# Score matmuls of the prompt attention units ordered over both halves of the contracted rows

**Trace summary.** How to read it: one execution, slowest core, us unless ns; L and a number is a source line. 1 busy time by engine, 2 the same in 40 slices (tenths; PEclk the granted TensorE clock), 3 DMA queues, 4 the chain that set the end, 5 groups by cost and what they waited for, 6 DMA issues and landing times.

```text
span 1576.6 us, 24617 instructions; the slowest of 8 cores (1566.4 to 1576.6 us)
## 1 busy us (share of the span) xinstructions
PE 1491.0 (95%) x9106; PEld 792.9 (50%) x9180; DVE 554.1 (35%) x1126; ACT 325.4 (21%) x749; POOL 61.9 (4%) x70
## 2 busy tenths in 40 slices
PE   4999988988699999999999999999999999999997
PEld 2544545555344456654446654445664445665443
DVE  3622667666284652221212222112222122221217
ACT  3623212222344441110001110001110001111222
POOL 1010000000000000000000000000000000000000
PEclk9999999999799999999999999999999999999998
DMA  9885563642952335475355335434633453354336
GB/s 222 183 127 60 87 102 73 125 83 65 287 147 54 54 54 104 73 139 92 79 82 80 54 54 92 69 54 61 95 60 54 68 93 54 54 80 81 54 54 240
DMA packets 113845, 147.51 MB, mean 94 GB/s; under 512 B 4289, under 2 KB 94145, under 8 KB 111841
## 3 DMA queue, kind: packets, MB, share of 16 engines
q0 software_dynamic: 94544, 93.95, 39.7%
q1 hardware_dynamic: 19186, 51.98, 10.6%
HBM read 215.61 MB, written 15.99 MB: 147 GB/s over the span
## 4 chain that ended last, share of the span: by engine, by line
PE 87%; DMA 3%; DVE 3%; issue 2%; SPq 2%; ACT 2%; DVEq 0%; POOL 0%; ACTq 0%; POOLq 0%
PE pb L588 32%; PE pb L605 31%; PE pb L571 7%; PE pb L382 6%; PE pb L421 3%; PE pb L409 3%; SPq L1246 2%; DMA MT<-UT 2%; ACT Pb L738 1%; DMA W<-w_in 1%; PE sc L465 1%; PE pb L447 1%; PE pb L361 1%; PE sc L361 1%; DMA xs<-xin 0%
## 5 line engine op out<-in xcount | busy, mean ns | idle before, releaser
L588 PE MATMUL pb<-xT,W 128*128 128x384 bf16 x3072 | 500.2, 326 | 0.1
L605 PE MATMUL pb<-W,AT 128*128 128x512 bf16 x2256 | 494.8, 379 | 2.5
L588 PEld LDWEIGHTS pb<-xT,W 128*128 128x128 bf16 x3072 | 300.4, 98 | 198.8 <-issue 0.2
L605 PEld LDWEIGHTS pb<-W,AT 128*128 128x128 bf16 x2304 | 225.4, 98 | 271.4
L824 ACT ACTIVATE rtmp<-pb 128x384 f32<-128x384 f32 x192 | 94.1, 490 | 774.2 <-PE pb L588 774.2
L1163 DVE TENSOR_TENSOR AT<-rtmp 128x384 bf16<-128x384 f32 x192 | 107.1, 558 | 391.1 <-ACT rtmp L824 391.1
L1174 DVE TENSOR_TENSOR h<-h,pb 128x512 f32<-128x512 f32 x144 | 99.1, 688 | 377.1 <-PE pb L605 377.1
L382 PE MATMUL pb<-W,xT 128*128 128x512 bf16 x436 | 103.3, 389 | 1.8 <-DMA W<-w_in 1.1
L409 PE MATMUL pb<-xT,W 128*128 128x384 bf16 (+1 forms) x384 | 73.2, 347 | 0.9 <-ACT QT L709 0.9
L667 ACT ACTIVATE sqscr<-h 128x512 bf16<-128x512 f32 x72 | 45.3, 629 | 121.0 <-DVE h L1174 84.7
L382 PEld LDWEIGHTS pb<-W,xT 128*128 128x128 bf16 x448 | 43.6, 100 | 50.6 <-issue 6.7
(11 more groups left out here) (140 smaller groups left out, 789.7 us busy)
## 6 DMA issues: line engine op xcount, KB each, us to landing
W<-w_up POOLq DMA_DIRECT2D x16, 2048.0 KB, 15.6
W<-w_down POOLq DMA_DIRECT2D x16, 2048.0 KB, 15.0
MT<-UT SPq DMA_DIRECT2D x128, 104.0 KB, 2.3
xs<-xin SPq DMA_DIRECT2D x10, 1024.0 KB, 7.3
W<-w_in POOLq DMA_DIRECT2D x8, 1024.0 KB, 19.7
W<-w_out POOLq DMA_DIRECT2D x4, 2048.0 KB, 14.8
y<-h SPq DMA_DIRECT2D x8, 1024.0 KB, 4.7
h<-xin SPq DMA_DIRECT2D x3, 2304.0 KB, 16.6
```

What stands on the lines that cost most here:

```text
L588: ins = e.matmul(PB[n % 4][:, 0:384], W[tile % 2][:, kc, fc * 128:(fc + 1) * 128], xT2[:, kc, tg * 384:(tg + 1) * 384], start=(kc == 0), s ...
L605: ins = e.matmul(PB[6 + k][:], AT[:, c, (b - 1) * 128:b * 128], W[tile % 2][:, c, :], start=(c == 0), stop=(c == 15))
```

**Timings so far.**

| what | value |
|---|---|
| time, median of 3 runs | 1577.49 us (1576.99 to 1577.62) |
| the profiled execution's own time | 1578.1 us |
| its span, slowest core (the eight: 1566.4 to 1576.6) | 1576.6 us |
| PE, DVE, ACT busy | 95%, 35%, 21% of the span |
| middle stage, 183 to 420 us: PE, DVE, ACT busy; granted clock | 194.7, 150.3, 51.3 us of 237; 0.93 |
| chain that ended last | PE 87%, DMA 3%, DVE 3%, SPq 2%, ACT 2% |
| of it: MT transfers; their issue (SPq L1246) | 2%; 2% |

**Computes.**

```python
# swa_prompt: 16 query heads, 4 key heads (4 query heads to each), head size 64, blocks of 128 rows
s = einsum('bnqkgd,bnskd->bnkgqs', qb, kk) * HEAD_DIM ** -0.5   # a block sees itself and the block before it
p = sink_probs(s, mask, sink)      # exp(s - m) / (sum + exp(sink - m)), m = max(row max, sink)
o = einsum('bnkgqs,bnskd->bnqkgd', p, vv)
# the outputs of all heads, beside those of a convolution branch, then go through w_out and an MLP
```

**Patch.** A prompt unit becomes two query heads of each of the two key heads of a pair (`jp`), instead of four query heads of one key head. The four score matmuls alternate between rows 0 to 63 and rows 64 to 127; consecutive ones write to different halves of `S4`. The sinks, the values and the place of the output are taken to match. The four sample units (`qbk` 9) are as before.

```diff
-        units = [(qbk, kvh) for qbk in [9] + list(range(1, 9)) for kvh in range(4)]
+        units = [(9, kvh) for kvh in range(4)] + \
+            [(qbk, jp, ip) for qbk in range(1, 9) for jp in range(2) for ip in range(2)]
...
         def pe_scores(e, a):
...
-            for i in range(4):
-                q_i = QT[h0:h0 + 64, jp, qbk - 1, i * 128:(i + 1) * 128]
-                out = PB[4 + i // 2][:, (i % 2) * 256:(i % 2) * 256 + 256]
-                if qbk < 9:
-                    ins = e.matmul(out, q_i, KT[h0:h0 + 64, jp, (qbk - 1) * 128:(qbk + 1) * 128], start=True, stop=True)
...
+            if qbk < 9:
+                _, jp, ip = units[a]
+                for i in range(2):
+                    for x in range(2):
+                        r = slice(64 * x, 64 * x + 64)
+                        ins = e.matmul(S4[:, 2 * x + i, :], QT[r, jp, qbk - 1, (2 * ip + i) * 128:(2 * ip + i) * 128 + 128],
+                                       KT[r, jp, (qbk - 1) * 128:(qbk + 1) * 128], start=True, stop=True)
...
         def pe_values(e, a):
...
+                kvh = units[a][1] if qbk == 9 else 2 * units[a][1] + i // 2
...
         def dve_max(e, a):
...
-                sin, sk4 = S4[:, :, 0:128], nsnk[:, 4 * kvh:4 * kvh + 4]
+                _, jp, ip = units[a]
+                sin = S4[:, :, 0:128]
+                sk4 = nsnk[:, 8 * jp:8 * jp + 8].rearrange("p (x i) -> p x i", x=2)[:, :, 2 * ip:2 * ip + 2]
...
-            e.scalar_tensor_tensor(out=negm[k][:], in0=mx[k][:], scalar=-0.125, in1=sk4, op0=ALU.mult,
+            e.scalar_tensor_tensor(out=q22(negm[k]), in0=q22(mx[k]), scalar=-0.125, in1=sk4, op0=ALU.mult,
                                    op1=ALU.min).then_inc(s_mx, 1)
...
-            e.tensor_tensor(out=dlt[k][:], in0=negm[k][:], in1=sk4, op=ALU.subtract).then_inc(s_dl, 1)
+            e.tensor_tensor(out=q22(dlt[k]), in0=q22(negm[k]), in1=sk4, op=ALU.subtract).then_inc(s_dl, 1)
...
         def dve_oev(e, a):
...
-                e.tensor_copy(QT[:, jp, qbk - 1, ho:ho + 256], ot).then_inc(s_at, 1)
+                _, jp, ip = units[a]
+                e.tensor_copy(QT[:, jp, qbk - 1, :].rearrange("p (x i t) -> p x i t", x=2, i=2)[:, :, ip, :],
+                              ot.rearrange("p (x t) -> p x t", x=2)).then_inc(s_at, 1)
                 return
```

More of the change, by code:

```diff
@@ L451, in pe_scores @@
         def pe_scores(e, a):
-            qbk, kvh = units[a]
-            jp, h0 = kvh // 2, (kvh % 2) * 64
+            qbk = units[a][0]
             if a >= 1:
@@ L460, in pe_scores @@
                 e.wait_ge(d_kc, 16)
-            for i in range(4):
-                q_i = QT[h0:h0 + 64, jp, qbk - 1, i * 128:(i + 1) * 128]
-                out = PB[4 + i // 2][:, (i % 2) * 256:(i % 2) * 256 + 256]
-                if qbk < 9:
-                    ins = e.matmul(out, q_i, KT[h0:h0 + 64, jp, (qbk - 1) * 128:(qbk + 1) * 128], start=True, stop=True)
-                else:
-                    e.matmul(out[:, 128:256], q_i, KT[h0:h0 + 64, jp, 1152:1280], start=True, stop=True)
+            if qbk < 9:
[5 more added lines that the diff above has]
+                                       KT[r, jp, (qbk - 1) * 128:(qbk + 1) * 128], start=True, stop=True)
+            else:
+                kvh = units[a][1]
+                jp, h0 = kvh // 2, (kvh % 2) * 64
+                for i in range(4):
+                    q_i = QT[h0:h0 + 64, jp, 8, i * 128:(i + 1) * 128]
+                    e.matmul(S4[:, i, 128:256], q_i, KT[h0:h0 + 64, jp, 1152:1280], start=True, stop=True)
                     for s4 in range(4):
-                        ins = e.matmul(out[32 * s4:32 * s4 + 32, 0:128], q_i[:, 32 * s4:32 * s4 + 32],
+                        ins = e.matmul(S4[32 * s4:32 * s4 + 32, i, 0:128], q_i[:, 32 * s4:32 * s4 + 32],
                                        KcT[h0:h0 + 64, 4 * i + s4, jp, :], start=True, stop=True,
@@ L961, in dve_y, with q22 @@
                             op0=ALU.add).then_inc(s_y, 1)
+        def q22(t):
+            return t[:].rearrange("p (x i) -> p x i", x=2)
         def dve_max(e, a):
-            qbk, kvh = units[a]
+            qbk = units[a][0]
             k = a % 2
@@ L989, in dve_max @@
                 e.wait_ge(s_mk, a + 1)
-                sin, sk4 = S4[:, :, :], nsnk[:, 16 + kvh:17 + kvh].to_broadcast([128, 4])
+                kvh = units[a][1]
+                sin = S4[:, :, :]
+                sk4 = nsnk[:, 16 + kvh:17 + kvh].unsqueeze(2).to_broadcast([128, 2, 2])
             e.tensor_reduce(out=mx[k][:], in_=sin, op=ALU.max, axis=mybir.AxisListType.X).then_inc(s_rx, 1)
@@ L1031, in dve_oev @@
         def dve_oev(e, a):
-            qbk, kvh = units[a]
-            jp, ho = kvh // 2, (kvh % 2) * 256
+            qbk = units[a][0]
             e.wait_ge(s_ot, a + 1)
@@ L1039, in dve_oev @@
             if qbk < 9:
-                e.tensor_copy(QT[:, jp, qbk - 1, ho:ho + 256], ot).then_inc(s_at, 1)
+                _, jp, ip = units[a]
+                e.tensor_copy(QT[:, jp, qbk - 1, :].rearrange("p (x i t) -> p x i t", x=2, i=2)[:, :, ip, :],
+                              ot.rearrange("p (x t) -> p x t", x=2)).then_inc(s_at, 1)
                 return
+            kvh = units[a][1]
+            jp, ho = kvh // 2, (kvh % 2) * 256
             for g2 in range(2):
```

**Predicted.** TensorE was taken to set the pace in the middle stage, waiting mostly for exponentials or MT. Saving 7.4 us less 1.8 us lost gave 5.6 us, hence 1572.0 us, range 1569.0 to 1576.8.

**After the run.** Change in run time: -0.28%.

The changed kernel is faster: the ratio of its time to that of the kernel before is 0.9972 (95% interval 0.996 to 0.9985), that is 4.4 us of 1577.0 (2.4 to 6.3). It took 1571.7 to 1574.0 us. Times and ratios here leave out executions in which one die ran at a lower clock than the other, which the kernel before has too. The profiled execution took 1571.72 us, with spans of 1561.6 to 1570.2 us over the eight cores.

A forecast was written before the change was run, and what follows sets the result against it.

The forecast's parts named there:

- That halves overlap: Prompt units' score matmuls on TensorE: matmuls of the two row halves overlap in pairs; taken as likely, shown by no row.
- 0.23 us a unit, 7.4 us in all: Prompt units' scores on TensorE: overlapping pairs save two times 256 columns, 0.23 us a unit, 7.4 us over 32 units.
- That it counts where TensorE waits, too: Units whose scores wait for the exponentials: the 0.23 us counts there too, as the scores lie in that loop.
- 1.8 us lost at the waits for shifted convolution input: Convolutions waiting for MT: saving since the transfers' release becomes longer waiting, there or at newly missed waits; some eight units, 1.8 us.
- The sum of 5.6 us: Whole kernel: 7.4 us saved on prompt units less 1.8 us lost around convolution waits, 5.6 us faster.
- VectorE's two-by-two operations and the output copy in two pieces cost nothing that TensorE sees: Prompt units: VectorE's four-column operations and the output copy in two pieces should cost TensorE nothing visible.
- The strongest way to the other side: Score matmuls on TensorE: halves don't overlap, or each switch drains the array, 0.1 us a unit; time 1580 us.

**Why the prediction was right, and where it was not exact.**

The main cause: score matmuls that contract over the two halves of the rows run side by side on TensorE, so that the four of a prompt attention unit hold it for 0.33 us instead of 0.53, 32 times on every core: 6.4 us less, on a stretch where TensorE, or a loop that contains these matmuls, sets the pace. The time fell by 4.4 us (2.4 to 6.3).

- *That halves overlap.* The prediction took this as likely without a row that shows it. It holds: in the changed kernel pairs start 6 and 16 ns apart, where matmuls of the same half start 109 ns apart. With the units regrouped in the same way but inside one half of the rows, a unit held TensorE for 0.54 us and the kernel took 1576.6 to 1577.1 us; with output banks alternating and the half unchanged, the ratio to the kernel before was 1.0001. So it is the halves, not the regrouping and not the banks alone. In every kernel in which the halves overlapped, each half also wrote to a bank of its own; whether two halves that write to one bank overlap, no run shows. The Trainium skill, "TensorE: Matmul & The Clock Gate", section "The mechanism", says that matmuls of different row groups overlap; the traces agree, with those 6 and 16 ns.
- *0.23 us a unit, 7.4 us in all.* Right in kind, a little large: 527 ns to 327 ns is 0.20 us in the median unit, and 32 times that 6.4 us. The forecast took two full spacings at 0.45 ns a column, from a projection of 16 matmuls in 2.77 us; but those 2.77 us hold the whole duration of the last matmul (326 ns), and the starts are 163 ns apart for 384 columns, 0.42 ns a column. Two spacings of 109 ns went, and the second matmuls of the pairs start up to 16 ns late. That slow units save more came true: the longest fell from 0.96 to 0.54 us, and summed over all 32 units the median core spent 6.8 us less on scores.
- *That it counts where TensorE waits, too.* Right. The forecast was that the saving holds also in units whose scores wait for the exponentials of the unit before, as the scores lie in that loop. In such a unit the wait stayed at 2.1 us while VectorE's start moved from 0.70 to 0.50 us after the first score matmul, and the loop from 6.83 to 6.63 us.
- *That it reaches the end.* With every score matmul issued twice, a unit held TensorE for 0.55 us and the time went back to 1.0008 of the kernel before (0.9999 to 1.0017): the score time given back is the gain given back.
- *1.8 us lost at the waits for shifted convolution input.* The forecast took off 0.23 us for each of some eight units, whose saving would turn into a longer wait of the convolution for the transfers that fill its input. This step is not shown. On the slowest core that wait rose from 15.1 to 16.5 us, which looks like the forecast, but the mean over eight cores rose only from 13.2 to 13.5 us, and the kernel with every score matmul issued twice, whose scores take as long as before, also had 16.5 us on its slowest core. What the runs show is this: the median core gained 6.4 us between the first prompt scores and the output projection, the worst core of each profile 4.9 us, and the time of the slowest core 4.4 us (2.4 to 6.3). The mean wait for the exponentials grew by 0.8 us, that for the convolution's input by 0.3 us, so a small part of the saving turned into waiting, most of it in another place than forecast. Why the worst core gains less than the median one stays open. The sum of 5.6 us lies within the interval of the 4.4 us measured, so the size of that loss can't be judged from the time. That the forecast of 1572.0 us came so close is in part luck: the saving was put 0.6 to 1.0 us too high, and the loss taken off it is not shown where it was expected.
- *VectorE's two-by-two operations and the output copy in two pieces cost nothing that TensorE sees.* Right, as far as the times tell: with the same operations and copies kept, but all four score matmuls of a unit in one half of the rows, the kernel took 1576.6 and 1577.1 us, and the kernel before 1576.0 to 1578.2 us on the same chip.
- *The strongest way to the other side*, a drain at every switch between halves, did not come: with every score matmul issued twice, alternating between the halves, four pairs in a row held TensorE for 0.55 us, 109 ns for each further pair.

What the prediction had not seen is that the order inside a unit is of no account. With both matmuls of one half ahead of both of the other, the ratio to the kernel before was 0.9968 (0.9955 to 0.998) and a unit held TensorE for 0.33 us, as when they alternate. What matters is that a unit has matmuls of both halves close together; the longest run of one half that was tried is four.

**What to carry to other kernels.**

Where matmuls contract over 64 rows, put work of both halves of the rows close together on TensorE: here four matmuls of 64 rows and 256 columns went from 0.53 to 0.33 us by a choice of which heads share a unit, with no other engine doing more. The two halves wrote to separate banks of the score buffer in all of this; keep that, as no run here shows the overlap without it. Judge the saving by the spacing of starts, not by the duration of one matmul, which stayed at 268 ns. To know what a saving on an engine is worth, give it back by doubled work and see whether the time returns.

**What the runs showed of the hardware that was not expected.**

- A matmul of the idle half passes those that wait for the other half. Issued four of one half and then four of the other, eight matmuls started in pairs 16 to 29 ns apart and held TensorE for 0.55 us, as when they alternate. As matmuls of one half alone start 109 ns apart, a pair must be one of each half, though the records do not name it. The Trainium skill, "TensorE: Matmul & The Clock Gate", section "The mechanism", says that matmuls start and end strictly in program order; the starts measured here, so read, do not agree. The Trainium skill, "TensorEngine Tiling (Array Packing)", section "Key Properties", says that tiles operate independently, and with that the starts agree.
- Leaving the 64-row matmuls costs more than staying: the first matmul of the next block of work started 201 to 202 ns after the last score matmul, in every kernel here, where the next matmul of the same half starts after 109 ns. That part of the 0.33 us was not touched by the change. Entering them costs as much again: after the last 384-column matmul of a projection the first score matmul started 258 ns later, where a transpose, which uses all 128 rows as the projection does, started 162 ns later (medians in the kernels before and after). So each visit to the 64-row matmuls costs some 0.19 us beside the matmuls themselves, by (201 - 109) + (258 - 162) ns.
